# Streamed hybrid block: the other tokens' x rows read behind weight tile 23 in place of 11, and normalised at tile 34 in place of 22

**Profiler page.** One profiled execution on the slowest core, in us unless ns is written; L12 is line 12 of the kernel. 1 busy time (PEld: TensorE's weight loads), 2 busy tenths in 40 slices (PEclk: granted clock), 3 DMA queues, 4 the chain that ended last, 5 costly groups with the idle time before them and its releaser, 6 DMA issues.

```text
span 688.6 us, 7287 instructions; the slowest of 8 cores (682.4 to 688.6 us)
## 1 busy us (share of the span) xinstructions
PE 613.6 (89%) x3138; PEld 244.2 (35%) x3138; DVE 117.4 (17%) x195; ACT 82.2 (12%) x153; POOL 147.2 (21%) x203
## 2 busy tenths in 40 slices
PE   2697999999999999999999999978777999976676
PEld 0234643333333344435433345513222223311133
DVE  4010023200031000013000000000883801030100
ACT  1020030000301340011000223201000001000000
POOL 5206000730111210060000011089782500000000
PEclk9997599999999999999999999999999999999999
DMA  9999789999999999999999999999999999999996
GB/s 275 339 345 343 243 292 314 345 349 345 342 320 345 345 344 346 328 338 344 347 342 329 333 347 345 344 330 336 345 344 343 331 336 339 347 344 337 339 336 238
DMA packets 31809, 228.54 MB, mean 332 GB/s; under 512 B 3584, under 2 KB 3856, under 8 KB 4384
## 3 DMA queue, kind: packets, MB, share of 16 engines
q1 hardware_dynamic: 31392, 226.83, 96.5%
q0 software_dynamic: 208, 1.08, 0.5%
q10 hardware_dynamic: 176, 0.16, 0.1%
HBM read 227.79 MB, written 0.26 MB: 331 GB/s over the span
## 4 chain that ended last, share of the span: by engine, by line
PE 62%; DMA 37%; SPq 0%; issue 0%; ACT 0%
DMA raw<-in_stream 33%; PE acc L596 29%; PE acc L638 18%; DMA raw<-in_w_out 4%; PE side L722 2%; PE acc L627 2%; PE side L667 2%; PE acc L600 2%; PE side L746 2%; PE side L761 1%; PE acc L843 1%; PE acc L607 0%; PE acc L622 0%; SPq L524 0%; PE side L807 0%
## 5 line engine op out<-in xcount | busy, mean ns | idle before, releaser
L596 PE MATMUL acc<-raw,xs_prm 128*64 128x512 f32 x1088 | 266.1, 614 | 37.2 <-DMA raw<-in_stream 30.2
L596 PEld LDWEIGHTS acc<-raw,xs_prm 128*64 128x64 f32 x1088 | 68.4, 138 | 188.3 <-issue 133.2
L638 PE MATMUL acc<-raw,m_cols 128*128 128x512 f32 x128 | 61.9, 628 | 0.7 <-DMA raw<-in_stream 0.7
L638 PE MATMUL acc<-raw,x_own 128*128 128x512 f32 x96 | 48.5, 601 | 0.0
L1443 POOL TENSOR_TENSOR tab<-decay,cosines 128x512 f32<-128x512 f32 x4 | 5.1, 1270 | 152.4 <-PE side L761 106.2
L638 PEld LDWEIGHTS acc<-raw,m_cols 128*128 128x128 f32 x128 | 24.0, 198 | 37.0 <-issue 36.1
L638 PE MATMUL acc<-raw,x_lo 128*128 128x512 f32 x64 | 34.2, 617 | 0.0
L1317 DVE TENSOR_TENSOR_SCAN own_w<-ssm_par,own_z 128x64 f32<-128x64 f32 x64 | 26.9, 495 | 0.2 <-POOL own_z L1525 0.2
L638 PEld LDWEIGHTS acc<-raw,x_own 128*128 128x128 f32 x96 | 17.6, 190 | 25.6 <-issue 25.6
L596 PE MATMUL acc<-raw,y_ssm 128*64 128x512 f32 x64 | 16.3, 630 | 9.4 <-DMA raw<-in_stream 9.4
L596 PE MATMUL acc<-raw,y_conv 128*64 128x512 f32 x64 | 15.5, 604 | 8.4 <-DMA raw<-in_stream 8.4
(11 more groups left out here) (294 smaller groups left out, 544.3 us busy)
## 6 DMA issues: line engine op xcount, KB each, us to landing
raw<-in_stream SPq DMA_DIRECT2D x204, 1024.0 KB, 17.8
raw<-in_w_out SPq DMA_DIRECT2D x7, 1024.0 KB, 12.9
mem_rows<-in_mem SPq DMA_DIRECT2D x1, 2048.0 KB, 18.0
x_rest<-in_x_rest_t SPq DMA_DIRECT2D x1, 1536.0 KB, 28.1
bc<-in_ssm_bc POOLq DMA_DIRECT2D x1, 1024.0 KB, 12.2
xs_prm<-in_x_own_t SPq DMA_DIRECT2D x1, 698.0 KB, 4.4
raw<-in_w_out SPq DMA_DIRECT2D x1, 512.0 KB, 8.9
raw<-in_w_out SPq DMA_DIRECT2D x2, 256.0 KB, 9.1
```

Of the source, the lines that this page charges most:

```text
L596: last = pe.matmul(acc[half[h], g.banks[0], :], y[:, i, :], w[h], start=first, stop=final and not g.gate)
L638: last = pe.matmul(acc[:, b, :], a, w[k], start=kt == 0, stop=kt == g.kts - 1)
```

**Old kernel.**

- median of 3 runs: 690.37 us (688.9 to 709.34)
- profiled execution, its own time: 690.4 us
- its span, slowest core (core 3): 688.6 us
- PE busy: 613.6 us (89%), granted clock 0.978 over the span
- DMA: 228.54 MB, mean 332 GB/s; the queue of the weights 96.5% of 16 engines' span
- x_rest load: 1536.0 KB, 28.1 us from issue to landing

**Reference program.**

```python
def reference(x, mem, norm_g, mem_norm_g, w_in, ...):
    xn = rmsnorm(x, norm_g[l])
    memn = rmsnorm(mem, mem_norm_g[l])
    (s_u, s_z, c_h, c_b, c_c, c_z, a_q, a_k, a_v, a_z, m_q, m_z) = jnp.split(xn @ w_in[l], split_at, axis=-1)
    y_ssm = ssm_branch(s_u, ..., w_glu[l]) * jax.nn.silu(s_z)
    y_conv = conv_branch(c_h, c_b, c_c, conv_w[l]) * jax.nn.silu(c_z)
    y_att = swa_branch(a_q, a_k, a_v, ...) * jax.nn.silu(a_z)
    y_mem = mem_branch(m_q, memn, w_mem_kv[l], ...) * jax.nn.silu(m_z)
    merged = jnp.zeros_like(x)
    for bi, yb in enumerate((y_ssm, y_conv, y_att, y_mem)):
        gate = jax.nn.sigmoid(xn @ w_merge[l, bi] + b_merge[l, bi])
        merged = merged + gate * (yb @ w_branch[l, bi])
    x = x + merged @ w_out[l]
    return x
```

**Patch.** The load of x_rest is issued after that of weight tile 23 (the 24th) in place of tile 11, and the normalisation steps are hung on tiles 34 to 37 in place of 22 to 25. No instruction is added or taken away.

```diff
@@ -464,8 +464,8 @@
         MEM_TR = 2
         LINE_AT = MEM_TR + WT + 2
         MA_Q = LINE_AT + 4
-        X_AFTER = 12
-        XR_AT = 22
+        X_AFTER = 24
+        XR_AT = 34
         KM_AT = end("km", 1) + 2
         MA_QK = KM_AT + 10
         MA_P = MA_QK + 7
```

**After the run.** Change in run time: -0.35%.

The changed kernel takes 687.61 us (median of 16 runs, 685.55 to 748.87) against 690.7 us (16 runs); the ratio is 0.9965, with a 95% interval of 0.995 to 0.998. It is faster by about 2.4 us, where 5.9 us (690.4 to 684.5) were forecast, and the same within 2%. Run once more on another chip beside two of the experiments, the ratio was 0.9975 (0.9962 to 0.9988). Some executions are longer because cores of one half of the chip are granted a lower clock: the ratios leave them out, and on the two chips where nearly every run was so (there the kernel before took 700.89 and 699.05 us) the mean span of cores 0 to 3 is compared and no interval is given.

The account below looks back on a forecast made before the run. The weight stream, about 341 GB/s, was taken to bound the kernel. The slowest core was to go from 688.6 to about 682.4 us; with 1.8 us between span and time, the forecast was 684.5 us, range 681.5 to 690.

Parts of the forecast that it names:

- The prediction's own way to end slower: Clock falls at tile 24 or in a gap, ring fills as before, late normalisation adds some 3 us: about 693 us.
- The stream sets the end, and time is lost only where the ring is full: Weight DMA at about 341 GB/s, 3.1 us a tile; one stall, 80 to 95 us on core 3, loses 7.6 us.
- The idle time behind x_rest goes: Core 3's 3.51 us wait vanishes: the tile awaited at 59.90 arrives at 55.3, before TensorE asks at 56.4.
- With it goes the fall of the clock: On core 3, the fall from 1.0 to 0.5 behind the idle stretch was expected to vanish with it.
- The bias products cost 7 us and TensorE trails by about 8 us: At full clock the small products take half of 13.83 us; TensorE's lag then stays at some 8 us.
- That is far from the ring's 24 us: In the weight ring, TensorE's lag of 8 us stays far below 24 us.
- x_rest is covered at tile 24: TensorE's lag of some 8 us covers the 4.6 us transfer of x_rest there, so no idle stretch follows.
- The slowest core goes from 688.6 to the 682.4 us of the undisturbed one: Core 3 would end at about core 2's time, core 2 having lost no stream: 6 us less.
- The sum itself: Slowest core from 688.6 to about 682.4 us, plus 1.8 us between span and time, given as 684.5 us.

**Why the prediction got the direction right and the size wrong.**

The main cause of the small gain: the weight ring still fills. The 32 products of 16 columns for the bias table, run one after the other behind tile 12, bring TensorE's clock from 1.0 (2.4 GHz) to 0.5 (1.2 GHz) by themselves, on every core, though no idle stretch over 0.7 us stands before them any more. From 60 to 120 us the stream lost 3.8 us before and still 2.5 us after. With the same products spread four to a tile in the changed kernel the clock stayed at 0.99 to 1.00 and the loss was 0.5 us; that kernel took 684.72 us, 0.9927 of the time before (0.990 to 0.9953), beside 0.9975 (0.9962 to 0.9988) for the change alone on that chip.

The measured 687.61 us lies inside the stated range, 681.5 to 690 us, but that range reaches to within 0.7 us of no change, and says little for the mechanism. The prediction's own way to end slower, that the clock falls elsewhere and the ring fills as before, is near to what happened; it looked for the fall at tile 24 or in a gap, and not at the products behind tile 12.

- *The stream sets the end, and time is lost only where the ring is full.* Right. With 30 of the 32 products left out of the changed kernel the loss over 60 to 120 us was 0.1 us, and cores 0 to 3 ended at 681.1 us against 684.9.
- *The idle time behind x_rest goes.* Right: it was 3.1 us on the mean of the cores, 3.51 on core 3, and is now at most 0.7 (core 6). TensorE reached the bias products 4.6 us earlier.
- *With it goes the fall of the clock.* Wrong, and this is the step that failed. A fall that came after two things, an idle stretch and a run of small products, was put down to the first alone. The trace of the kernel before already told them apart. Core 0, stretches of 1 us:

```profile
57.00:58.00 1.00, 0.00 (x0) 0.00 (x0) 0.00 (x0) 0.00 (x0) 0.67 (x4) 1.00 0.89 336
60.00:61.00 1.00, 1.00 (x6) 0.24 (x3) 0.00 (x0) 0.00 (x0) 0.74 (x4) 0.50 0.99 352
64.00:65.00 1.00, 1.00 (x11) 1.00 (x10) 0.00 (x0) 0.00 (x0) 1.00 (x2) 1.00 0.98 344
67.00:68.00 1.00, 1.00 (x7) 1.00 (x6) 0.00 (x0) 0.00 (x0) 0.00 (x0) 0.50 1.02 336
80.00:81.00 1.00, 1.00 (x5) 0.34 (x6) 0.00 (x0) 0.00 (x0) 0.00 (x0) 1.00 0.96 328
```

  The clock fell after the idle stretch, came back with dense work, and fell again some 3 us into the small products, which began at 62.79 us, though TensorE was busy without a break; it was back once the big matmuls had run for some 6 us. Cores 4, 5 and 6 show both falls too, cores 1 and 2 only the second, and on cores 3 and 7 the two merged into one. The change took the first fall away and left the second. The Trainium skill, page "TensorE: Matmul & The Clock Gate", section "Part 1: The HAM clock gate (the "warmup" mystery)", says that a monitor of how busy the array is gates its clock and that activity releases it; the rows agree for the idle stretch, behind which the clock was 0.50. They show besides that it fell to 0.50 while matmuls of 16 columns ran without a gap. Whether it is their few columns, their 32 rows or the weight load that each of them needs was not told apart.
- *The bias products cost 7 us and TensorE trails by about 8 us.* Mis-sized. They took 10.7 us on the mean of the cores (11.6 before), and the slow heavy unit behind them 2.4 us over its 3.70 (2.9 on core 3). The table's second step (1.92 us) and the transposes of mq (0.66 us) were left out of the sum. Together some 16 us.
- *That is far from the ring's 24 us.* Wrong as well: the DMA of core 3 was down to 239 GB/s at 75 to 80 us, when only the products and the slow heavy unit were behind TensorE, 11.0 + 2.9 = 13.9 us of extra work. With the products spread the extra work comes to about 8.0 + 1.9 + 0.7 = 10.6 us, and little was lost (0.5 us). In these runs the room of eight tiles lies somewhere between the two, not at 8 x 3.1 us. A slot is taken from the issue of its load on, and a load took 19.7 us from issue to landing (median, kernel after); how much of the missing room that accounts for is open.
- *x_rest is covered at tile 24.* Half right: no idle stretch followed. But its 4.6 us had served before as a pause in the demand for slots just ahead of the small products. Taken away there, all tiles up to 23 want their slot 4.6 us earlier, while TensorE was 5.5 us earlier. Only 0.9 us was won against the stream. Moved to its new place the load stood in the same queue behind a tile that waited for a slot, and was issued at 85.28 us on core 3. With the products spread, the place of the load as such is worth nothing that the runs can tell: x_rest behind tile 11 and behind tile 23 gave 339.1 and 338.4 GB/s over 60 to 120 us.
- *The slowest core goes from 688.6 to the 682.4 us of the undisturbed one.* Wrong on what core 2 is. It was not undisturbed: it took over what core 3 left, which hid a stall of its own at 87 us. In the kernel before, core 2:

```profile
83.00:84.00 1.00, 1.00 (x3) 0.38 (x2) 0.00 (x0) 0.00 (x0) 0.00 (x0) 1.00 1.03 434
87.00:88.00 1.00, 1.00 (x8) 0.57 (x8) 0.00 (x0) 0.04 (x1) 0.00 (x0) 1.00 0.36 74
```

  and core 3:

```profile
83.00:84.00 1.00, 1.00 (x4) 0.20 (x4) 0.00 (x0) 0.00 (x0) 0.00 (x0) 1.00 0.02 8
```

  434 and 8 GB/s from 83 to 84 us, where both have about 341 otherwise. The 7.6 us that core 3 lost were in part its neighbour's gain, and the mean of the two (685.5 us) tells more than either. The Trainium skill, page "HBM Reference", section "Specifications (TRN2)", says that two cores share a stack's bandwidth, some 358 GB/s each, and that one alone measures about 425; the trace has 341 and 434. Over all cores the mean span went from 684.2 to 683.1 us on the chip where both were run, and to 681.5 with the products spread. In the time of the slowest core the last is 0.73% or 5.0 us, near the 5.9 us that had been forecast for the change alone. (The sum itself has a slip: 682.4 + 1.8 us is 684.2, not 684.5; it changes nothing.)

That the later normalisation plays no part in the gain is likely and not settled: moved alone, it gave 700.63 us against 700.89 and 699.42 against 699.05, too rough to exclude 0.2%, while the stream still lost 3.5 and 4.6 us from 60 to 120 us, against 3.8 before. It does matter where the products are spread: with the normalisation still at tile 22, the spread kernel with x_rest behind tile 11 took 688.78 us, 0.9994 of the time before, because ScalarE's copy of the bias table, moved along with the products, came just ahead of the squares of x_rest and TensorE then waited 2.8 us for their sum.

**What to carry to other kernels.**

When a clock falls behind an idle stretch, look at what TensorE ran just behind it: a run of narrow matmuls can be the cause though the engine shows no gap. Break such runs up among dense matmuls, and look at what the steps that move with them now meet. Here the moved load and normalisation gave 0.25 to 0.35%, the same with the run broken up 0.73%, and the run broken up with nothing else moved 0.06%, within the noise, for the wait that it made. In a ring fed by one queue in order, a load that is not part of the ring is also a pause in the demand for slots: moving it moves that pause too, so compare the consumer's progress with the stream's, not with the clock on the wall.

**What the runs showed of the hardware that was not expected.**

- The clock fell to 0.5 between 2.2 and 4.7 us after the start of 32 matmuls of 32 rows x 16 columns that were issued without a gap (11 records a us at clock 1.00, 6 or 7 at 0.50), on all eight cores of the kernel after. It did so on six cores of the kernel before; on the two others it was still down from the idle stretch. With four of them at a time, about 1 us, between dense matmuls of 1 to 4 us the changed kernel had a clock of 0.99 or 1.00 over 60 to 120 us on every core.
- A core whose neighbour stood still drew 434 GB/s, against 341 when both streamed.
